# A stick-breaking attention loop: its head pairs, its values product and its gate in another order and layout

## The chip, the cores and the metric

The kernel runs on one core of one Trainium2 chip. The metric is the device time of one execution in microseconds (us), the median of the runs shown.

## The reference, cut to what matters

The program computes two blocks on 256 tokens of width 1024. The change lies in the first block's second layer, a stick-breaking attention with 16 heads of width 64, then its gated output projection.

```python
kv_in = rms_norm(x, kv_norm)
k_all, v_all = jnp.split(kv_in @ w_kv, 2, axis=-1)
k_sh = rms_norm(split_heads(k_all), k_norm); v_sh = split_heads(v_all)
q, z = jnp.split(rms_norm(x, b_norm) @ b_w_in, 2, axis=-1)
q = rms_norm(split_heads(q), b_q_norm)
# per head and block of 128 rows t, keys s before t:
logits = q @ k.T * SB_SCALE
log_keep = where(mask, log_sigmoid(-logits), 0)
later = reverse cumsum over s of log_keep, less log_keep
a = where(mask, exp(log_sigmoid(logits) + later), 0);  o = a @ v
x = x + (o * silu(z)) @ b_w_out
x = x + (p @ ple_w) * sigmoid(x @ ple_gate_w)
```

Since log_sigmoid(-l) is minus softplus(l), the kernel adds minus the sums of softplus to the logits in the same bank by a product with a triangle of -1, and one exponential gives the attention weights.

## The kernel before, in words

The whole program is one instruction stream per engine, joined by counting semaphores. `plan` lists every use of the eight banks of accumulator memory (PSUM) in TensorE's order, with the engine that empties it; `begin(name)` on TensorE waits until the use of that bank before is emptied, `filled(name)` on VectorE and ScalarE waits until TensorE has finished it. The order of work is the order in which the code of each engine is written.

**Large products.** A 1024 x 512 block of weights comes by DMA (SyncE's queue) into a ring of two slots, in two halves. ScalarE makes the rounded high part `whi` (`fill`, `refill`), VectorE the rest `wlo`, each of them for a half of 128 x 2048 elements, in three part buffers. So `refill(name, half)` fills what lies three halves ahead, and it can begin when TensorE has used the half of that name. `product` (L744) multiplies it: for each half of k and each of two token blocks t, four k of three matmuls (high x high, high x low, low x high; L735 to L737), the tokens stationary and 512 weight columns moving. It can call functions after the first t (`first`) and between the halves (`between`). k, v, q, the two blocks of z (`zb`) and `b_out` all go this way; k, q, v and zb have the norm's gain folded in by four shorter instructions per half (L1330, L1720).

**The order around the change.** TensorE does k, v (two blocks each), turns k (`turn`, L728: 128 x 128 transposes by a product with the identity), q, zb 0, and zb 1 with the turn of q between its halves. ScalarE empties z with Silu. Then comes the stick loop with nothing else beside it. It goes over pairs of heads j with a lag of two pairs (`LAG`): `stick_logits(j)` (L885 to L891: two heads at once on 64 rows of the array each, then masks in bf16), `stick_logs` of pair j-2 (L898, L901, L903: whole blocks by a matrix of -1, the triangle with the high part and with the low part), `stick_values` of pair j-3 (L912 to L914: the weights `a` stationary, 128 x 128, and 64 columns of v moving, three float32 matmuls a head). At j = 2 three of the four `ple` products (L844: float32, 512 columns moving) are put in, the fourth after the loop. ScalarE does, for one head at a time, |l| (L1465), exp (L1466), ln(1+.) (L1480) and the last exp (L1473). VectorE does the softplus (L2085), its rounded high part (L2090) and its low part (L2094), and the gate (L2100: outputs times z, by tokens). After the loop the gated output `h` is turned (`turn("o1")`), split in high (L1303) and low part (L1708), and `b_out` begins. Behind it the output adds to x, the gate product `gate1` follows, and then block two.

Of the kernel before, what the change touches and what calls it, by code (L numbers as in the profile page):

```python
# [41 lines left out]
LAG = 2  # L42
# [129 lines left out]
def plan():  # L172
# [19 lines left out]
    gemm(u, "v", 2, "a")  # L192
    turned(u, "k")
    gemm(u, "q", 2, "a")
    gemm(u, ("zb", 0), 1, "a")
    for k in range(4):
        u.add(("T", "q", k), "va"[k % 2], bank=2 + k)
    u.add((("zb", 1), 0, 0), "a", bank=6)
    u.add((("zb", 1), 0, 1), "a", bank=7)
    for j in range(NH // 2 + LAG + 1):  # L200
        for i in (2 * j, 2 * j + 1):
            if i < NH:
                u.add(("logits", i), "", bank=i % 6)
        if j == LAG:
            for n in range(3):
                u.add(("ple1", n // NT, n % NT), "v", bank=6 + n % 2)
        for i in (2 * (j - LAG), 2 * (j - LAG) + 1):
            if 0 <= i < NH:
                u.add(("loga", i), "a", bank=i % 6)
        for i in (2 * (j - LAG - 1), 2 * (j - LAG) - 1):  # L210
            if i >= 0 and i % 4 == 3:
                u.add(("stick_out", i // 4), "v", bank=6 + i // 4 % 2)
    u.add(("ple1", 1, 1), "a", bank=5)
    turned_in_two(u, "o1")
    rolled(u, "b_out", "x1", "v")
# [101 lines left out]
def loads(w):  # L317
# [21 lines left out]
    two("v", w_kv, D, "v")  # L339
    two("q", b_in, 0, "q")  # L340
    for nb in range(2):
        add(("zb", nb), [(0, cols(b_in, D + 512 * nb, D + 512 * nb + 512))], (("zb", nb), 0, 1))
    two("b_out", b_out, 0, "b_out")
# [32 lines left out]
def program(nc, w, out):  # L376
# [21 lines left out]
    with ExitStack() as ctx:  # L398
# [6 lines left out]
        ps = [ctx.enter_context(nc.psum_tensor(f"bank{i}", [P, 512], F32)) for i in range(8)]  # L405
# [4 lines left out]
        sp_hi = nc.alloc_sbuf_tensor_at("sp_hi", [P, 4, 384], F32R, offset=nc.sbuf_base)  # L410
        sp_lo = nc.alloc_sbuf_tensor_at("sp_lo", [P, 4, 384], F32R, offset=nc.sbuf_base + 4 * KC * S)
# [5 lines left out]
        hidT_lo = sb("hidT_lo", [P, 4, S], F32R)  # L417
        work = sb("work", [P, 12288])
        aux = sb("aux", [P, 5504])
# [66 lines left out]
        sp_high, sp_low = sem("sp_high"), sem("sp_low")  # L486
        hid_made, hid_high, hid_low = sem("hid_made"), sem("hid_high"), sem("hid_low")
# [29 lines left out]

        ident, tneg = const("ident"), const("tneg")
        q_tok, k_tok, v_tok, z_tok = (tok(2048 * n) for n in range(4))
        u_tok = q_tok  # L520
        p_tok = work[:, 8192:9216].rearrange("p (l t n) -> p l t n", l=2, t=NT)
# [5 lines left out]
        logs, sps, sticks = (aux[:, 1536 * n:1536 * n + 1536].rearrange("p (b n) -> p b n", b=4) for n in range(3))  # L527
# [167 lines left out]
        def _(pe):  # L695
# [48 lines left out]
            def product(stage, nb, name, width=512, turned_by=None, gelus=False, between=None, first=None, pieces=False,  # L744
                        amid=None):

                banks = [begin((stage, nb, t)) for t in range(NT)]
                for half in range(2):
# [4 lines left out]
                    for t in range(NT):  # L753
                        for kk in range(4):
# [3 lines left out]
                            if turned_by and nb == 0 and t == 0 and k % 2 == 0:  # L758
                                emptied(("T", turned_by, k // 2))
# [78 lines left out]
            def ple(l, nb, t):  # L838

                b = begin((f"ple{l}", nb, t))  # L840
                pe.wait_ge(ple_landed, 16 * (l + 1))
                emptied(("pT", l))
                for k in range(2):
                    last = pe.matmul(b[:, :], pT[:, l, k, t * P:(t + 1) * P],  # L844
                                     ple_rows[:, k, nb * 512:(nb + 1) * 512], start=(k == 0), stop=(k == 1))
                last.then_inc(pe_done, 1)

            def out_and_gate(l, stage, turned):

                for nb in range(2):  # L850
                    product(stage, nb, (stage, nb), turned_by=turned, between=(
                        lambda: turn(f"x{l}", x, units=(0, 1), ready=x_has(stage))) if nb else None)
# [14 lines left out]
            for stage in ("k", "v"):  # L867
                for nb in range(2):
                    product(stage, nb, (stage, nb), turned_by="kv" if stage == "k" else None, first=(
                        lambda: turn("kv", x, units=(2, 3), ready=x_gated(0))) if (stage, nb) == ("k", 0) else None)  # L870
            turn("k", k_tok, ready=lambda k: pe.wait_ge(heads_normed, 1 + k // 2))
            for nb in range(2):
                product("q", nb, ("q", nb), turned_by=None)
            product(("zb", 0), 0, ("zb", 0))
            product(("zb", 1), 0, ("zb", 1),
                    between=lambda: turn("q", q_tok, ready=lambda k: pe.wait_ge(heads_normed, 3 + k // 2)))
            pe.wait_ge(masks_ready, 5)
            def stick_logits(c):
# [15 lines left out]
            def stick_logs(n):  # L894

                b = bank(("loga", n))
                pe.wait_ge(sp_ready, n + 1)
                pe.matmul(b[:, P:S], allneg[:, :], sps[:, n % 4, S:S + P], start=False, stop=False,  # L898
                          skip_group_check=True)
                pe.wait_ge(sp_high, n + 1)  # L900
                pe.matmul(b[:, 0:384], tneg_r[:, :], sp_hi[:, n % 4, :], start=False, stop=False, skip_group_check=True)  # L901
                pe.wait_ge(sp_low, n + 1)
                pe.matmul(b[:, 0:384], tneg_r[:, :], sp_lo[:, n % 4, :], start=False, stop=True,  # L903
                          skip_group_check=True).then_inc(pe_done, 1)

            def stick_values(n):
                b = begin(("stick_out", n // 4)) if n % 4 == 0 else bank(("stick_out", n // 4))
                o = b[:, (n % 4) * P:(n % 4) * P + P]
                emptied(("loga", n))
                a = sticks[:, n % 4, :]  # L910
                vh = v_tok[:, :, n * HD:(n + 1) * HD]
                pe.matmul(o[:, 0:HD], a[:, 0:P], vh[:, 0, :], start=True, stop=True)  # L912
                pe.matmul(o[:, HD:P], a[:, P:S], vh[:, 0, :], start=True, stop=False)
                last = pe.matmul(o[:, HD:P], a[:, S:S + P], vh[:, 1, :], start=False, stop=True)  # L914
                if n % 4 == 3:
                    last.then_inc(pe_done, 1)

            for j in range(NH // 2 + LAG + 1):
                if j < NH // 2:
                    stick_logits(j)  # L920
                if j == LAG:
                    for n in range(3):
                        ple(1, n // NT, n % NT)
                for i in (2 * (j - LAG), 2 * (j - LAG) + 1):
                    if 0 <= i < NH:
                        stick_logs(i)
                for i in (2 * (j - LAG - 1), 2 * (j - LAG) - 1):
                    if i >= 0:
                        stick_values(i)
# [336 lines left out]
        def _(act):  # L1266
# [173 lines left out]
            for nb in range(2):  # L1440
                refill(("v", nb), 0)
                tokens_out("v", nb, v_tok, 1)
                if nb == 0:
                    refill(("v", 0), 1)
# [1055 lines left out]
```

## Time and profile before

| what | value |
|---|---|
| runs | 869.32, 869.88, 867.98 us (median 869.32) |
| profiled execution, span from first to last instruction | 866.2 us |
| its own time beside its span | the page has no other time for it than the span |
| TensorE busy | 851.7 us, 98% of the span |
| VectorE, ScalarE, GpSimd busy | 591.9, 441.4, 117.3 us |
| mean granted TensorE clock | 1.000 |
| stick loop, first L885 to first b_out matmul | 213.13 to 252.32 us |

Times in the timeline are the start and the duration of an instruction. Matmuls overlap, so that the distance from one start to the next is what one costs, not its duration. A float32 matmul shows as two records.

### The profile page before, as it was taken

Reading aid. Unit: us, or ns where it says so; the run is one execution under the profiler, and the core shown is the slowest. Engines: PE = TensorE matmul, PEld = TensorE weight load, DVE = VectorE, ACT = ScalarE, POOL = GpSimd, SP = SyncE. Lnnn points to the kernel's source line nnn. Section 1 sums busy time; section 2 is a strip of 40 time slices with the busy share of each in tenths; the row PEclk is TensorE's granted clock in tenths of the full one; section 3 lists DMA queues with packets and bytes.
Section 4 is the critical chain, followed back from the end, with each engine's and each line's share of the span. In section 5 each row is a group of like instructions: output and inputs, shape, how many; then the busy total and the mean of one; then the engine's idle time right before and its main releaser. Section 6 shows DMA issues by size and latency. Waiting matters only on the chain.

```text
span 866.2 us, 13480 instructions
## 1 busy us (share of the span) xinstructions
PE 851.7 (98%) x5659; PEld 737.0 (85%) x5659; DVE 591.9 (68%) x738; ACT 441.4 (51%) x591; POOL 117.3 (14%) x74
## 2 busy tenths in 40 slices
PE   8999999999999999999999999999989999999998
PEld 7887888888788887888988889997868999999996
DVE  5684677666756678888788788786975655555553
ACT  6644466556953656754553446443164644444441
POOL 0100001111000004123144344540000000000000
PEclk9999999999999999999999999999999999999999
DMA  9927645555004436226455565556976465555621
GB/s 332 372 75 246 239 146 196 194 194 184 11 22 154 160 98 244 97 97 210 157 198 167 207 231 195 209 190 140 282 265 235 151 210 182 188 190 194 194 98 48
DMA packets 68405, 155.96 MB, mean 180 GB/s; under 512 B 3145, under 2 KB 6954, under 8 KB 68346
## 3 DMA queue, kind: packets, MB, share of 16 engines
q1 hardware_dynamic: 65312, 146.80, 50.1%
q0 software_dynamic: 2224, 7.67, 2.6%
q10 hardware_dynamic: 810, 0.63, 0.5%
q8 instruction: 45, 0.74, 0.3%
q14 instruction: 14, 0.11, 0.0%
HBM read 146.70 MB, written 7.34 MB: 178 GB/s over the span
## 4 chain that ended last, share of the span: by engine, by line
PE 91%; DVE 6%; ACT 2%; issue 1%; DMA 0%; ACTq 0%; DVEq 0%
PE bank L735 19%; PE bank L736 19%; PE bank L737 19%; PE bank L1062 7%; PE bank L1064 7%; PE bank L1060 7%; PE bank L728 3%; PE bank L844 2%; PE bank L834 1%; PE bank L946 1%; PE bank L885 1%; DVE pT L1826 1%; PE bank L1133 1%; PE bank L1122 1%; DMA vrows<-in_vecs 0%
## 5 line engine op out<-in xcount | busy, mean ns | idle before, releaser
L1725 DVE TENSOR_TENSOR wlo<-ring,whi 128x2048 fp32r<-128x2048 f32 (+1 forms) x103 | 251.7, 2449 | 135.3 <-ACT whi L1334 135.0
L1334 ACT ACTIVATE whi<-ring 128x2048 fp32r<-128x2048 f32 (+1 forms) x104 | 198.4, 1909 | 208.3 <-PE bank L737 143.2
L735 PE MATMUL bank<-whi,hT 128*128 128x512 f32 (+1 forms) x512 | 201.6, 394 | 3.2 <-DVE wlo L1955 1.4
L737 PE MATMUL bank<-whi,hT 128*128 128x512 f32 (+1 forms) x512 | 198.8, 388 | 0.0
L736 PE MATMUL bank<-wlo,hT 128*128 128x512 f32 (+1 forms) x512 | 198.7, 388 | 0.0
L1060 PE MATMUL bank<-hT,whi 128*128 128x256 f32 x512 | 145.3, 284 | 0.0
L1062 PE MATMUL bank<-hT,whi 128*128 128x256 f32 x512 | 144.9, 283 | 0.0
L1064 PE MATMUL bank<-hT,wlo 128*128 128x256 f32 x512 | 144.8, 283 | 0.0
L735 PEld LDWEIGHTS bank<-whi,hT 128*128 128x128 f32 x512 | 96.1, 188 | 25.0 <-issue 2.7
L737 PEld LDWEIGHTS bank<-whi,hT 128*128 128x128 f32 x512 | 96.1, 188 | 19.6
L736 PEld LDWEIGHTS bank<-wlo,hT 128*128 128x128 f32 x512 | 96.2, 188 | 19.0 <-issue 0.5
L1060 PEld LDWEIGHTS bank<-hT,whi 128*128 128x128 f32 x512 | 98.2, 192 | 0.6
L1062 PEld LDWEIGHTS bank<-hT,whi 128*128 128x128 f32 x512 | 98.2, 192 | 0.5
L1064 PEld LDWEIGHTS bank<-hT,wlo 128*128 128x128 f32 x512 | 98.2, 192 | 0.0
L735 PE MATMUL bank<-whi,hidT_hi 128*128 128x512 f32 x224 | 88.0, 393 | 0.0
L736 PE MATMUL bank<-wlo,hidT_hi 128*128 128x512 f32 x224 | 87.4, 390 | 0.0
L737 PE MATMUL bank<-whi,hidT_lo 128*128 128x512 f32 x224 | 87.2, 389 | 0.0
L1720 DVE SCALAR_TENSOR_TENSOR wlo<-ring,vcols,whi 128x512 fp32r<-128x512 f32 x64 | 43.8, 745 | 20.6 <-ACT whi L1330 20.6
L1330 ACT ACTIVATE whi<-ring,vcols 128x512 fp32r<-128x512 f32 x64 | 40.9, 711 | 19.3 <-PE bank L737 17.0
L735 PEld LDWEIGHTS bank<-whi,hidT_hi 128*128 128x128 f32 x224 | 42.1, 188 | 9.7 <-issue 1.2
L737 PEld LDWEIGHTS bank<-whi,hidT_lo 128*128 128x128 f32 x224 | 42.1, 188 | 9.0
L736 PEld LDWEIGHTS bank<-wlo,hidT_hi 128*128 128x128 f32 x224 | 42.1, 188 | 8.2
(296 smaller groups left out, 1026.9 us busy)
## 6 DMA issues: line engine op xcount, KB each, us to landing
ring<-in_w_ff SPq DMA_DIRECT2D x64, 1024.0 KB, 5.3
ring<-in_ple_gate_w SPq DMA_DIRECT2D x8, 1024.0 KB, 5.0
ring<-in_w_kv SPq DMA_DIRECT2D x8, 1024.0 KB, 5.0
ring<-in_b_w_in SPq DMA_DIRECT2D x8, 1024.0 KB, 5.0
ring<-in_a_w_in SPq DMA_DIRECT2D x7, 1024.0 KB, 13.1
ring<-in_w_in SPq DMA_DIRECT2D x6, 1024.0 KB, 5.8
ring<-in_w_glu SPq DMA_DIRECT2D x6, 1024.0 KB, 10.1
ring<-in_a_w_out SPq DMA_DIRECT2D x4, 1024.0 KB, 5.7
```

What stands on the lines that cost most here:

```text
L728: last = pe.transpose(b[0:width, cc * S + t * P:cc * S + t * P + P], src[:, t, c * width:(c + 1) * width], ident)
L735: pe.matmul(bank_cols, high[:, at[0], at[1]], w_high, start=first, stop=False)
L736: pe.matmul(bank_cols, high[:, at[0], at[1]], w_low, start=False, stop=False)
L737: return pe.matmul(bank_cols, low[:, at[0], at[1]], w_high, start=False, stop=last)
L844: last = pe.matmul(b[:, :], pT[:, l, k, t * P:(t + 1) * P], ple_rows[:, k, nb * 512:(nb + 1) * 512], start=(k == 0), stop=(k == 1))
L1060: pe.matmul(b[:, at:at + S], w_high[:, kk, cols], hT_hi[:, k, :], start=k == 0 and at == 0, stop=False, skip_group_check=True)
L1062: pe.matmul(b[:, at:at + S], w_high[:, kk, cols], hT_lo[:, k, :], start=False, stop=False, skip_group_check=True)
L1064: last = pe.matmul(b[:, at:at + S], w_low[:, kk, cols], hT_hi[:, k, :], start=False, stop=k == KC - 1, skip_group_check=True)
L1330: ins = act.activation(whi[at][:, n], ring[:, slot[name], cols][:, n], ACT.Copy, scale=gain(gained[name[0]], 4 * (g % 2) + kk))
L1334: act.activation(whi[at], raw_rows(g), ACT.Copy).then_inc(high_made, 1)
L1720: ins = dve.scalar_tensor_tensor(out=wlo[at][:, n], in0=ring[:, slot[name], cols][:, n], scalar=gain(gained[name[0]], 4 * (g % 2) + kk), i ...
L1725: dve.tensor_tensor(wlo[at], raw_rows(g), whi[at], ALU.subtract).then_inc(low_made, 1)
```

## The change

- **Order.** v moves behind q and z: TensorE does k, q, z, then v. The stick loop's first pairs run between the halves of v's two products; its last sums and values run inside the first block of `b_out` (after its first t, and between its halves). The ple products go one half at a time, one in each of six steps.
- **Pairs.** ScalarE and VectorE handle both heads of a pair in one instruction of 128 x 768 instead of two of 128 x 384; for this the eight banks become one tensor, so that two neighbours can be read at once. softplus is written over `logs`.
- **Values stationary.** 64 columns of v are the stationary operand and `a` moves, with 256 and 128 columns, the two heads of a pair into partitions 0 to 63 and 64 to 127 of a bank. The output comes out with features on the partitions, as `b_out` needs it, so `turn("o1")` is gone.
- **Gate transposed.** z is computed transposed as well: `turned_product` has 128 x 128 weight blocks stationary and 256 columns of tokens moving. The norm's factor per token, which lay in Silu's scale, is now a row: `rows_of_rstd` multiplies two diagonals by a matrix of -1, VectorE copies it out and scales z by it, ScalarE then does Silu in place.
- **Split of the gated output.** `oz_split` (ScalarE) and `oz_low` (VectorE) make high and low part per quarter while the loop runs.

```diff
@@ plan and tensor engine @@
-LAG = 2
+PAIR_BANKS = (0, 4, 2)
+PLE_STEPS = {2: 7, 4: 6, 6: 7}
...
+            def rows_of_rstd():
+                b = begin("rows")
+                pe.wait_ge(diag_ready, NT)
+                for t in range(NT):
+                    last = pe.matmul(b[:, t * P:(t + 1) * P], allneg[:, :], diag[:, t, :], start=True, stop=True)
+                last.then_inc(pe_done, 1)
+
+            def turned_product(name, between=None):
...
+                            pe.matmul(to, w_high[:, kk, cols], hT_hi[:, k, :], start=k == 0 and at == 0, stop=False,
+                                      skip_group_check=True)
+                            pe.matmul(to, w_high[:, kk, cols], hT_lo[:, k, :], start=False, stop=False,
+                                      skip_group_check=True)
+                            last = pe.matmul(to, w_low[:, kk, cols], hT_hi[:, k, :], start=False, stop=k == KC - 1,
+                                             skip_group_check=True)
...
+                for o, vh, a in sides:
+                    pe.matmul(o, vh[:, 0, :], a[:, 0:S], start=True, stop=False, skip_group_check=True)
+                for o, vh, a in sides:
+                    last = pe.matmul(o[:, P:S], vh[:, 1, :], a[:, S:384], start=False, stop=True, skip_group_check=True)
...
-            for j in range(NH // 2 + LAG + 1):
...
-            ple(1, 1, 1)
-            turn("o1", h, ready=lambda k: emptied(("stick_out", k)))
-            out_and_gate(1, "b_out", "o1")
-
+            def sums_behind_logits(i):
+                stick_sums(i)
+                if i + 2 < NH // 2:
+                    stick_logits(i + 2)
+                stick_sums_low(i)
+
+            product("v", 0, ("v", 0), between=lambda: stick_logits(0))
+            stick_logits(1)
+            product("v", 1, ("v", 1), between=lambda: sums_behind_logits(0))
+            for i in range(1, NH // 2 - 1):
+                sums_behind_logits(i)
+                ple(1, (i - 1) // 4, (i - 1) // 2 % 2, ks=((i - 1) % 2,))
+                stick_values(i - 1)
+
+            def last_sums():
+                stick_sums(NH // 2 - 1)
+                stick_sums_low(NH // 2 - 1)
+                stick_values(NH // 2 - 2)
+
+            def last_values():
+                stick_values(NH // 2 - 1)
+                ple(1, 1, 1)
+
+            out_and_gate(1, "b_out", "o1", first=last_sums, amid=last_values)
@@ scalar engine @@
+            refill(("v", 0), 0)
+            stick_abs(0)
+            stick_logarithms(0)
+            tokens_out("v", 0, v_tok, 1)
+            refill(("v", 0), 1)
+            stick_abs(1)
+            stick_logarithms(1)
+            refill(("v", 1), 0)
+            stick_exp(0)
+            stick_abs(2)
+            stick_logarithms(2)
+            tokens_out("v", 1, v_tok, 1)
+            for i in range(1, NH // 2):
+                if i + 2 < NH // 2:
+                    stick_abs(i + 2)
+                stick_exp(i)
+                if i + 2 < NH // 2:
+                    stick_logarithms(i + 2)
+                if i in (3, 5, 7):
+                    oz_split((i - 3) // 2)
             copy_out(("ple1", 1, 1), pl_tok[1][:, 1, 512:D])
-            turned_high("o1", None)
-            refill(("zb", 1), 1)
+            oz_split(3)
+            refill(("v", 1), 1)
             refill(("b_out", 0), 0)
@@ vector engine @@
+            softplus(7)
+            oz_low(1)
+            ple_out(1, 0)
+            gated(2)
+            oz_low(2)
+            gated(3)
+            oz_low(3)
+            refill(("v", 1), 1)
             refill(("b_out", 0), 0)
```

## Rows read from the trace of the kernel before

**Rows 1.** The page: engines busy, the chain that ended last, one costly group.
```profile
PE 851.7 (98%) x5659; PEld 737.0 (85%) x5659; DVE 591.9 (68%) x738; ACT 441.4 (51%) x591; POOL 117.3 (14%) x74
PE 91%; DVE 6%; ACT 2%; issue 1%; DMA 0%; ACTq 0%; DVEq 0%
L1334 ACT ACTIVATE whi<-ring 128x2048 fp32r<-128x2048 f32 (+1 forms) x104 | 198.4, 1909 | 208.3 <-PE bank L737 143.2
```

**Rows 2.** Windows: length, busy us of each engine, granted clock, DMA share, GB/s.
```profile
168.00:206.00 38.00, 38.00 (x170) 31.43 (x169) 26.41 (x34) 22.59 (x35) 6.67 (x2) 1.00 0.57 190
227.39:231.06 3.67, 3.67 (x33) 3.44 (x32) 2.82 (x7) 3.57 (x10) 0.00 (x0) 1.00 0.02 4
```

**Rows 3.** Timeline of weight loads (PEld), one step of the loop.
```profile
227.39 0.30 PEld L885 LDWEIGHTS bank<-work 64*128 64x128 f32 x4
228.25 0.10 PEld L890 LDWEIGHTS bank<-bf 128*128 128x128 bf16 x1
...
228.43 0.30 PEld L898 LDWEIGHTS bank<-aux,allneg 128*128 128x128 f32 x2
...
229.51 0.36 PEld L912 LDWEIGHTS bank<-work,aux 128*128 128x128 f32 x2
...
230.69 0.30 PEld L914 LDWEIGHTS bank<-work,aux 128*128 128x128 f32 x2
231.06 0.30 PEld L885 LDWEIGHTS bank<-work 64*128 64x128 f32 x4
```

**Rows 4.** Timeline: neighbours in a product with 512 columns moving.
```profile
207.82 0.40 PE L736 MATMUL bank<-wlo,hT 128*128 128x512 f32 x1
208.05 0.39 PE L737 MATMUL bank<-whi,hT 128*128 128x512 f32 x1
```

**Rows 5.** Timeline: neighbours in a product of block two with 256 columns moving.
```profile
453.08 0.28 PE L1060 MATMUL bank<-hT,whi 128*128 128x256 f32 x1
453.20 0.28 PE L1062 MATMUL bank<-hT,whi 128*128 128x256 f32 x1
```

**Rows 6.** Timeline of block two: float32 matmuls on four column tiles.
```profile
615.72 1.95 PE L1200 MATMUL bank<-spare,work 128*32 128x128 f32 x64
```

**Rows 7.** Waits of TensorE between 124 and 300 us.
```profile
PE bank L885 <- ACT aux L1473: 0.6, 1, 0.6
PE bank L728 <- DVE x L2002: 0.3, 1, 0.3
```

**Rows 8.** Timeline of the loop's end and of the start of b_out.
```profile
248.33 1.94 PE L844 MATMUL bank<-ple_rows,pT 128*128 128x512 f32 x4
...
250.11 1.91 PE L728 MATMUL bank<-cst,h 128*128 128x128 f32 x16
...
250.31 0.60 ACT L1281 ACTIVATE work<-bank 128x512 f32<-128x512 f32 x1 [3.91 <-PE bank L844]
...
252.32 0.47 PE L735 MATMUL bank<-whi,hT 128*128 128x512 f32 x1 [0.31 <-DVE hT L1708]
```

**Rows 9.** Timeline of VectorE: the next weight split behind the turned output.
```profile
254.70 2.29 DVE L1725 TENSOR_TENSOR wlo<-ring,whi 128x2048 fp32r<-128x2048 f32 x1 [0.53 <-ACT whi L1334]
```

**Rows 10.** Groups by line, 213 to 250.2 us: count, busy, mean ns, idle before.
```profile
L1466 ACT ACTIVATE aux<-aux 128x384 f32<-128x384 f32 x16 | 8.4, 524 | 0.5
L2085 DVE SCALAR_TENSOR_TENSOR aux<-bank,aux 128x384 f32<-128x384 f32 x16 | 8.1, 549 | 3.9 <-ACT aux L1480 3.9
L1480 ACT ACTIVATE aux<-aux 128x384 f32<-128x384 f32 x16 | 7.4, 507 | 0.0
L1473 ACT ACTIVATE aux<-bank 128x384 f32<-128x384 f32 x16 | 7.1, 480 | 2.5 <-PE bank L903 2.3
L2090 DVE CAST sp_hi<-aux 128x384 fp32r<-128x384 f32 x16 | 4.9, 350 | 0.0
L2100 DVE TENSOR_TENSOR h<-bank,work 128x512 f32<-128x512 f32 x4 | 2.7, 683 | 2.7 <-PE bank L914 2.7
```

More of the change, by code:

```diff
@@ L745, in product @@
                         amid=None):
-                banks = [begin((stage, nb, t)) for t in range(NT)]
+                banks = {}
                 for half in range(2):
@@ L874, in _ @@
-            product(("zb", 0), 0, ("zb", 0))
-            product(("zb", 1), 0, ("zb", 1),
-                    between=lambda: turn("q", q_tok, ready=lambda k: pe.wait_ge(heads_normed, 3 + k // 2)))
+            def rows_of_rstd():
+                b = begin("rows")
+                pe.wait_ge(diag_ready, NT)
+                for t in range(NT):
+                    last = pe.matmul(b[:, t * P:(t + 1) * P], allneg[:, :], diag[:, t, :], start=True, stop=True)
+                last.then_inc(pe_done, 1)
@@ new lines, in turned_product @@
+            def turned_product(name, between=None):
+                banks = [begin((name, 0, n)) for n in range(2)]
+                for half in range(2):
+                    g = 2 * order[name] + half
+                    w_high, w_low = part_views(g, 4, 512)
+                    pe.wait_ge(low_made, g + 1)
+                    for c in range(4):
+                        cols = slice(c * P, (c + 1) * P)
+                        at = S * (c % 2)
+                        to = banks[c // 2][:, at:at + S]
+                        for kk in range(4):
+                            k = 4 * half + kk
+                            pe.matmul(to, w_high[:, kk, cols], hT_hi[:, k, :], start=k == 0 and at == 0, stop=False,
[4 more added lines that the diff above has]
+                                             skip_group_check=True)
+                        if half and c % 2:
+                            last.then_inc(pe_done, 1)
+                        elif half == 0 and c == 3:
+                            last.then_inc(first_used, 1)
+                    if between and half == 0:
+                        between()
@@ new lines, in _ @@
+            for nb in range(2):
+                product("k", nb, ("k", nb), turned_by="kv", first=None if nb else (
+                    lambda: turn("kv", x, units=(2, 3), ready=x_gated(0))))
+            for nb in range(2):
+                product("q", nb, ("q", nb))
+            rows_of_rstd()
+            turn("k", k_tok, ready=lambda k: pe.wait_ge(heads_normed, 1 + k // 2))
+            turned_product(("zb", 0))
+            turned_product(("zb", 1),
+                           between=lambda: turn("q", q_tok, ready=lambda k: pe.wait_ge(heads_normed, 3 + k // 2)))
@@ L906, in stick_values @@
[L906 to L915, printed above, removed]
-                    last.then_inc(pe_done, 1)
@@ L918, in _ @@
[L918 to L929, printed above, removed]
@@ L930, in _, with stick_sums @@
-            ple(1, 1, 1)
-            turn("o1", h, ready=lambda k: emptied(("stick_out", k)))
-            out_and_gate(1, "b_out", "o1")
+            def stick_sums(c):
+                pair = [bank(("loga", 2 * c + odd)) for odd in range(2)]
+                at = 2 * (c % 2)
+                pe.wait_ge(sp_ready, c + 1)
+                for odd, b in enumerate(pair):
+                    pe.matmul(b[:, P:S], allneg[:, :], logs[:, at + odd, S:S + P], start=False, stop=False,
+                              skip_group_check=True)
+                pe.wait_ge(sp_high, c + 1)
+                for odd, b in enumerate(pair):
+                    pe.matmul(b[:, 0:384], tneg_r[:, :], sp_hi[:, at + odd, :], start=False, stop=False,
+                              skip_group_check=True)
```

297 lines of the change are left out of this document (176 added, 121 removed).

## The prediction

> **What bounds the kernel now.** I read the page first, then the windows around the stick loop, then one step of it in the timeline, then TensorE's waits. The page has TensorE busy 98% of the span and on 91% of the chain that ended last [rows 1]. So only two things can shorten the kernel: fewer TensorE microseconds, or the 2% in which it stands still. The clock was 1.00 both in the large products and in the loop [rows 2], so no time can come back from it. A step of the loop (one pair of heads) takes 3.67 us; in it TensorE is busy 3.67 us, ScalarE 3.57 and VectorE 2.82 [rows 2]. The loop is thus bound by TensorE, with ScalarE one tenth of a microsecond behind. That matters: "software-pipelined into the neighbours" fills gaps, and there are hardly any gaps. The waits show a single stop of 0.6 us in the loop [rows 7], where the first logits after the three ple products wait for the first exponential. What can be won must come from the matmuls themselves.
>
> The step splits by where the weight loads start [rows 3]: logits 227.39 to 228.43 (1.04, of it 0.86 the float32 products up to 228.25 and 0.18 the masks), sums 228.43 to 229.51 (1.08), values 229.51 to 231.06 (1.55).
>
> **Values stationary.** Before, a head takes three float32 matmuls of 64 moving columns behind 128 x 128 stationary ones, six records a head, and 1.55 us a pair. After, a pair has four matmuls, two with 256 and two with 128 moving columns, the two heads on separate halves of the array's columns. The price depends on whether the two halves run at once. The nearest rows: the logits move the same columns (256 and 128 a head, float32, two heads on separate halves of the rows) and take 0.86 us a pair [rows 3]. And the tap products of block two, on four column tiles, do 64 records of 128 columns in 1.95 us [rows 6], 0.030 us a record. A four-k float32 product alone: the ple product, 4 records of 512 columns, starts at 248.33 and the next thing at 250.11, 1.78 us, or 0.445 per 512 columns [rows 8], so a record of 128 columns costs 0.11 alone. Column tiles thus ran at nearly four at a time. I take 0.86 for a pair; the saving is 0.69 a pair, 8 x 0.69 = 5.5 us. Bounds: with both heads at once and nothing around them 768 columns become 384 x 2 records x 0.445/512 = 0.67 (saving 7.0); one head after the other it is 1.33 (saving 1.8).
>
> More changes between array shapes come with it: per pair two before (into and out of the 64-row logits), four after. From the last values load (230.69, plus the 0.22 at which the loads follow each other) to 231.06 is 0.15 us of dead time [rows 3], which I take as the price of a change. Two more in eight pairs, with some of it already inside the 0.86: 8 x 0.15 = 1.2 us; bounds 0 and 2.4.
>
> The Trainium skill's TensorEngine Tiling (Array Packing), section Key Properties, says that changing the tiling mode, not just the tile, drains TensorE. This trace agrees as far as the 0.15 us go; by that rule alone each of the 16 added changes costs something, and the sum has it.
>
> **No turn of the output.** From the end of ple at 250.11 to the first b_out matmul at 252.32 are 2.21 us: 16 transposes and then the wait for high and low part [rows 8]. All of it goes: 2.2 us.
>
> **The stop at the first exponential** (0.6 us, [rows 7]) goes, since the first pairs have v's halves between them. Half a product of 512-column matmuls is 24 x 0.23 [rows 4] = 5.5 us. Pair 0 needs from its logits to its softplus |l|, exp and ln on ScalarE and three VectorE instructions, some 5 us, and ScalarE also has two splits of 2 to 2.9 us and the emptying of v in this stretch; the sums of pair 0 come 1.5 products after the logits' first half, about 12 us later. Covered. Saved: 0.6.
>
> **Transposed z.** A block was 48 matmuls at 0.227 us (the pitch of [rows 4], over long runs) = 10.9 us. It becomes 96 with 256 columns, whose pitch in block two is 0.12 us [rows 5] = 11.5 us. Two blocks: +1.3 us. The form and the operands (weights stationary, tokens moving) are those of the row. As an upper bound I take half the row's duration of 0.28, 0.14 us: 13.4 us a block, +5.1 for both. The rows of rstd: four records of 128 columns plus the change of what is loaded, +0.5 us (0.44 to 1).
>
> **Order.** k, q, z, v in place of k, v, q, z is the same work. Does a split come late? In the large products ScalarE is busy 22.6 of 38 us and VectorE 26.4 of 38 [rows 2], DMA 0.57. I put down the three splits ahead, the norms, the turns and z's new VectorE scaling (four instructions of some 0.69 us, [rows 10]) one after another: the low part of v's first half comes at about 188 us, needed at 193; those of the later halves have 3 to 6 us. Cost nothing; the cover is these 3 us.
>
> **The loop on the other engines.** TensorE's step becomes sums 1.08 + logits 1.04 + half a ple 0.88 + values 0.86 + 0.15 = 4.0 us, six times. ScalarE: 384 columns take 0.48 to 0.52 [rows 10], 512 take 0.60 [rows 8], 2048 take 1.91 [rows 1]; the slope is 0.85 ns a column, so 768 take about 0.82. Four a step with hand-offs: 3.45, and the split of the output (0.6) every second step: 3.75. VectorE: 0.93 + 0.55 + 0.93, and in every second step ple_out, the gate and the low part at 0.69 each or less: 3.4. Latency: from a pair's logits to its sums ScalarE has at most 3.3 us of work, with the exponential of two pairs before among it, and VectorE 0.93 to the first and 2.4 to the last sum, 4.4 in all; TensorE comes back after two steps less the logits, over 6 us. So TensorE stays the bound, by a quarter of a microsecond against ScalarE.
>
> **Tail.** In b_out, the last quarter needs: values of pair 7, gate 0.69, ScalarE's split, VectorE's low part. ScalarE has the copy of the last ple product in front of this split, and that product ends 1.78 us after the values. So from the values' end 1.78 + 0.1 + 0.6 + 0.6 + 0.1 + 0.7 = 3.9 us pass, while TensorE has ple (1.78) and two k of six (1.36) = 3.1. A stop of 0.8 us, and some tenths at quarter 1 behind softplus(7). I take 1.0 (bounds 0 and 3).
>
> **The sum.** 5.5 + 2.2 + 0.6 = 8.3 saved; 1.3 + 0.5 + 1.2 + 1.0 = 4.0 added; net 4.3 us. The rest of the kernel follows TensorE and moves forward as a whole. The span of 866.2 becomes 861.9; the median lies 3.1 us above the span, and I leave that as it is: 869.3 - 4.3 = 865.0 us.
>
> **Rivals.**
> - *The two heads don't run at once.* Values then take 1.33 instead of 0.86, 8 x 0.47 = 3.8 us dearer: 868.8, which is no change. For it: the trace shows float32 concurrency only for rows 64 x 2 and for column tiles of 32. Against it: [rows 6].
> - *Nothing stands in the way.* Values at 0.67 (1.5 better), switches free (1.2), no stop in the tail (1.0): 861.3. For it: weight loads of 64 columns are shorter, which may pay for the changes.
> - *ScalarE becomes the bound, and the time is worse than before.* It is in order, and b_out's second block is now split behind the last `oz_split`. I get its low part at 258.2 against a need at 258.9; before, it was made at 257.0 [rows 9] for a need at 263.2. So every microsecond by which ScalarE is late after the loop goes to TensorE. If a 768-column instruction over two banks saved nothing over two of 384 and had its hand-offs exposed (1.1 us), ScalarE's step is 4.4 + 0.15 + 0.3 = 4.85, 0.85 over TensorE's: seven steps give 6 us, less 4.3, and 0.7 more at the split: 871.7. It decides from 0.9 us an instruction. Against it: the slope between 512 and 2048 columns.
> - *The change doesn't overlap as it says:* b_out waits for the last values after all. The last pair's chain in the open is 5 us on both engines: 869 to 870.
>
> **How the numbers follow.** Forecast and its neighbourhood (862.5 to 867) 0.58; nothing in the way 0.14; heads serial 0.13; ScalarE the bound 0.10; no overlap 0.05. A measurement of this kernel tells 0.2% (1.7 us) from no change. Faster takes the first two and a part of the third and last: 0.75. Same: 0.14. Slower: 0.11. The range goes from 860.8 to 868.9: it leaves out the slow rivals and a little at the fast end.
>
> **What would show it.** Right: no transposes that read h between the loop and b_out; values of a pair at 0.7 to 0.9 us from load to load; z's matmuls at 0.12; steps of 3.9 to 4.1 us with TensorE waiting for nobody; one wait of about 1 us in b_out on a low part. Wrong: pairs of values at 1.3; TensorE waiting for ScalarE's exponential or for softplus in the loop; a wait for the split weights at b_out's second block or at v's first; z's matmuls above 0.13.

## The result: slower, and where the time went

| what | before | after |
|---|---|---|
| median of the runs | 869.3 us | 876.2 us |
| span of the profiled execution | 866.2 us | 873.3 us |

The ratio is 1.0086, with a 95% interval of 1.0074 to 1.0098. The forecast was 4.3 us less; it came to 6.9 us more.

The page of the kernel after has these two lines in the places of [rows 1]: engines busy, then the shares of the chain that ended last.

```profile
PE 851.9 (98%) x5711; PEld 734.0 (84%) x5711; DVE 595.3 (68%) x717; ACT 437.6 (50%) x559; POOL 117.1 (13%) x74
PE 89%; DVE 6%; ACT 3%; issue 1%; DMA 0%; ACTq 0%; DVEq 0%
```

TensorE is as busy as before, and the span is 7.1 us longer. So it either stands still for longer, or works more slowly somewhere. The waits of TensorE between 120 and 310 us of the kernel after (line, releaser, us in total, times, longest) answer this; they stand against [rows 7]:

```profile
PE bank L928 <- issue: 6.8, 1, 6.8
PE bank L768 <- DVE hT L2246: 0.6, 1, 0.6
PE bank L761 <- DVE x L2127: 0.3, 1, 0.3
```

The stop of 0.6 us at the first exponential is gone, as forecast. A new one of 6.8 us stands ahead of L928, the first matmul of the transposed z. Its releaser is "issue": the profile has no engine for it. The reader has to find it. In TensorE's timeline of the kernel after, the stop lies between the turn of k (L761) and z:

```profile
165.76 0.61 PE L912 MATMUL bank<-sig,allneg 128*128 128x128 f32 x4
166.20 1.91 PE L761 MATMUL bank<-cst,work 128*128 128x128 f32 x16
174.89 0.55 PE L928 MATMUL bank<-hT,whi 128*128 128x256 f32 x1 [6.78 <-issue]
175.24 0.42 PE L930 MATMUL bank<-hT,whi 128*128 128x256 f32 x1
```

In VectorE's timeline of the same stretch, one instruction ends 0.10 us before TensorE starts again:

```profile
163.49 2.73 DVE L1845 SCALAR_TENSOR_TENSOR wlo<-ring,vcols,whi 128x512 fp32r<-128x512 f32 x4
167.03 1.23 DVE L2167 TENSOR_TENSOR work<-work,rsh 128x1024 f32<-128x1024 f32 x1 [0.80 <-POOL rsh L2553]
169.13 2.74 DVE L1845 SCALAR_TENSOR_TENSOR wlo<-ring,vcols,whi 128x512 fp32r<-128x512 f32 x4 [0.88 <-ACT whi L1428]
171.78 1.22 DVE L2159 TENSOR_TENSOR aux<-work 128x1024 f32<-128x1024 f32 x1
...
174.29 0.17 DVE L2161 TENSOR_SCALAR msh<-ssh 128x16 f32<-128x16 f32 x1
174.37 0.42 DVE L2192 COPY sig<-bank 128x256 f32<-128x256 f32 x1
```

L2192 is the copy of the row of rstd out of its bank, ended at 174.79. TensorE had made that row by 166.4. The copy waited 8 us in VectorE's order, behind the scaling of q's first half, a weight split and the sums of squares of q's second half (L2159 to L2161). The weights of z, the reason one would look for first, were there: both halves of its first block were split before 166.3 (L1845, the second of them from 163.49). The plan of the banks explains it: `rows` takes bank 7, and `turned_product` of z's block 0 asks for its banks 6 and 7 both at its start. So its first matmul waits for a copy of a result that it doesn't read.

The windows of the kernel after (columns as in [rows 2]) show a second loss right behind it:

```profile
168.10:174.89 6.79, 0.01 (x1) 0.03 (x1) 5.85 (x10) 2.45 (x6) 0.35 (x1) 0.77 0.63 217
174.89:178.70 3.81, 3.81 (x18) 3.81 (x19) 1.47 (x4) 0.00 (x0) 2.55 (x1) 0.52 0.38 145
178.70:184.00 5.30, 5.30 (x47) 5.30 (x46) 0.00 (x0) 1.42 (x3) 0.00 (x0) 1.00 0.01 3
```

After the stop the mean granted clock is 0.52 for 3.8 us, which is nearly all at the lower level (1.2 GHz), and 1.00 (2.4 GHz) behind it. Up to 178.45 the matmuls came every 0.21 us instead of every 0.12, about 1.5 us in all. In the prediction the clock was written off ("no time can come back from it"); it could go the other way.

A third part lies far behind the change. The turn of x between the halves of b_out's second block starts 5.8 us later than before (274.73 against 268.90), a turn in the first MLP block 7.0 us later (419.57 against 412.62), and the span ends 7.1 us later. Between them is a wait that the kernel before does not have, in TensorE's waits of the kernel after from 272 us on:

```profile
PE bank L1158 <- DVE x L1881: 0.9, 1, 0.9
```

L1158 is the first matmul of the MLP, L1881 the add of w_o's output to x. `plan` hands out banks in rotation wherever none is named. Up to the turn ahead of w_o the kernel after takes 11 banks fewer in this way than the kernel before, so the counter stands three banks back in the ring of eight. In the kernel before, the first MLP block's banks had last held w_o's first block and a turn; now they had held w_o's second block, whose add to x VectorE does late.

### The profile page after: what moved, and what is told of

Same layout as the page of the kernel before. It is cut to its first block, busy times and chain, and to the rows that moved or that the text cites. A ratio compares the mean times of both kernels' runs of the same rounds, so it can differ in the third digit from the quotient of the medians.

```text
span 873.3 us, 13523 instructions
## 1 busy us (share of the span) xinstructions
PE 851.9 (98%) x5711; PEld 734.0 (84%) x5711; DVE 595.3 (68%) x717; ACT 437.6 (50%) x559; POOL 117.1 (13%) x74
## 4 chain that ended last, share of the span: by engine, by line
PE 89%; DVE 6%; ACT 3%; issue 1%; DMA 0%; ACTq 0%; DVEq 0%
PE bank L768 18%; PE bank L769 17%; PE bank L770 17%; PE bank L1158 7%; PE bank L1160 7%; PE bank L1162 7%; PE bank L761 2%; PE bank L883 2%; PE bank L928 1%; PE bank L930 1%; PE bank L932 1%; PE bank L871 1%; DVE hT L1833 1%; PE bank L1044 1%; PE bank L960 1%
## 5 line engine op out<-in xcount | busy, mean ns | idle before, releaser
L768 PE MATMUL bank<-whi,hT 128*128 128x512 f32 (+1 forms) x480 | 190.0, 396 | 3.7 <-DVE wlo L2080 1.5
L770 PE MATMUL bank<-whi,hT 128*128 128x512 f32 (+1 forms) x480 | 186.5, 388 | 0.0
L769 PE MATMUL bank<-wlo,hT 128*128 128x512 f32 (+1 forms) x480 | 186.4, 388 | 0.0
L1158 PE MATMUL bank<-hT,whi 128*128 128x256 f32 x512 | 145.4, 284 | 0.9 <-DVE x L1881 0.9
L768 PEld LDWEIGHTS bank<-whi,hT 128*128 128x128 f32 x480 | 90.1, 188 | 25.4 <-issue 3.5
L770 PEld LDWEIGHTS bank<-whi,hT 128*128 128x128 f32 x480 | 90.1, 188 | 18.5
L769 PEld LDWEIGHTS bank<-wlo,hT 128*128 128x128 f32 x480 | 90.2, 188 | 17.8 <-issue 0.7
L1158 PEld LDWEIGHTS bank<-hT,whi 128*128 128x128 f32 x512 | 98.2, 192 | 1.8 <-DVE x L1881 1.3
L1845 DVE SCALAR_TENSOR_TENSOR wlo<-ring,vcols,whi 128x512 fp32r<-128x512 f32 x64 | 43.8, 747 | 27.0 <-ACT whi L1428 27.0
```

The source lines that it names most:

```text
L768: pe.matmul(bank_cols, high[:, at[0], at[1]], w_high, start=first, stop=False)
L769: pe.matmul(bank_cols, high[:, at[0], at[1]], w_low, start=False, stop=False)
L770: return pe.matmul(bank_cols, low[:, at[0], at[1]], w_high, start=False, stop=last)
L1158: pe.matmul(b[:, at:at + S], w_high[:, kk, cols], hT_hi[:, k, :], start=k == 0 and at == 0, stop=False, skip_group_check=True)
L1845: ins = dve.scalar_tensor_tensor(out=wlo[at][:, n], in0=ring[:, slot[name], cols][:, n], scalar=gain(gained[name[0]], 4 * (g % 2) + kk), i ...
```

## Experiments

Each run has its ratio to the kernel before on the same chip, whose medians there were 868.4 to 868.6 us; in the measurement of the result above it was 869.3. So a difference between the medians of two runs can be off by some tenths. Also, in the S5 stage of block two, from 600 to 640 us, each profile shows other waits (r5's has one of 3.3 us with "issue" as its releaser, others one of 0.4 to 0.8 us for DMA). Small differences are therefore also read from **the stretch** of the change alone: from the turn of x ahead of k to the turn of x between the halves of b_out's second block. It is 144.65 us long in the kernel before (124.25 to 268.90) and 150.71 in the kernel after (124.02 to 274.73).

**r1: rows in another bank.**

```diff
-    u.add("rows", "v")
+    u.add("rows", "v", bank=4)
+    u.turn += 1
```

> The kernel after, with one edit: the small product that makes the row of rstd (rows) writes bank 4 instead of bank 7. Theory A (bank): the new 6.8 us stop ahead of the first transposed z product comes from its second bank, 7, which it asks for at its start and which VectorE has yet to empty of rows, behind a weight split and the head means. Then the stop goes, and with it the half clock of the first 16 matmuls behind it (16 x 0.10 = 1.5 us): span 873.3 - 8.3 = 865.0, median about 867.9. Rival B (weights): the stop is a wait for the split weights of z, whose matmul stands behind it; then nothing moves, 876. Rival C (the stop only moves to the turn of q or to z's second block, since VectorE is as late as before): 870 to 876.

(`turn` is the counter of the rotation; moved on by one, it leaves every other use its bank.) Measured: 867.66 us, ratio to before 0.9993 (0.9984 to 1.0003). That is 8.5 us less than the kernel after by the medians and 8.6 in the stretch (142.10 us), from one bank number. In r1's timeline z follows the turn of k at once:

```profile
166.48 1.91 PE L762 MATMUL bank<-cst,work 128*128 128x128 f32 x16
168.15 0.36 PE L929 MATMUL bank<-hT,whi 128*128 128x256 f32 x1
```

Rivals B and C fall: no weight was late, and the stop did not move.

**r2: the same bank, an earlier copy.** VectorE's copy of rows moves up, from behind the second head means.

```diff
             half_scale(q_tok, 0)
+            b = filled("rows")
+            dve.tensor_copy(neg_rows, b[:, 0:S]).then_inc(dve_emptied, 1)
             refill(("q", 1), 1)
...
             half_means(q_tok, 1)
-            b = filled("rows")
-            dve.tensor_copy(neg_rows, b[:, 0:S]).then_inc(dve_emptied, 1)
```

> The kernel after, with bank 7 kept for rows, but VectorE copies it out one weight split and the head means earlier (right after the scaling of q's first half). Theory A: TensorE would wait until about 168.8 instead of 174.9, so 6.1 us and the 1.5 us of half clock come back: median about 868.6. Rival B (weights): 876. If the bank is the cause, this and the other bank for rows must give nearly the same time by two different ways.

Measured: 868.35 us, ratio 0.9999 (0.999 to 1.0007). The stop of 6.8 us is down to 0.6. The two ways meet within 0.7 us (0.8 in the stretch, 142.92): what TensorE waited for was this copy, through the bank.

**r4: work in the stop.** 28 float32 products of 128 x 128 ahead of z's block 0.

```diff
+            pe.wait_ge(act_emptied, u.emptied(("q", 0, 1)))
+            for _ in range(28):
+                pe.matmul(ps[4][:, 0:P], allneg[:, :], allneg[:, :], start=True, stop=True, skip_group_check=True)
             turned_product(("zb", 0))
```

> The kernel after with 28 small float32 products of 128 columns (6.2 us, results unused) in the place of most of the stop. Theory A: the stop itself stays, as VectorE sets it, but the granted clock stays at its upper level, so that only the 1.5 us come back: about 874.7. Rival: the slow first matmuls behind the stop (0.21 instead of 0.12 us) come from something else than the idle time, such as the weights just written; then 876.2.

Measured: 874.5 us, ratio 1.0069 (1.0054 to 1.0083). TensorE's timeline of r4 around the filled stop:

```profile
168.74 6.42 PE L950 MATMUL bank<-allneg 128*128 128x128 f32 x56
175.68 0.35 PE L928 MATMUL bank<-hT,whi 128*128 128x256 f32 x1 [0.53 <-issue]
175.87 0.28 PE L930 MATMUL bank<-hT,whi 128*128 128x256 f32 x1
175.99 0.28 PE L932 MATMUL bank<-hT,wlo 128*128 128x256 f32 x1
```

z starts as late in the stretch as in the kernel after, but at 0.12 us a matmul from the start. The stretch is 149.12 us long, 1.6 less than the kernel after's (1.7 less by the medians). So 1.6 us of the loss were the clock after the idle time, and not fresh weights.

**r3: the rotation set right behind the attention too.** r1, and

```diff
+    u.turn += 3
     turned_in_two(u, "o2")
```

> Bank 4 for rows, and three banks skipped in the rotation ahead of the turn of o2, so that everything behind uses the banks that it used in the kernel before. Theory D: the other 1.1 us of the loss (w_o to the first MLP block, far behind the change) comes from the rotation of banks, which the change shifts by three: the first MLP block then waits for a late add to x of w_o's second block. Then 1.1 us less than with bank 4 alone: about 866.8, and no wait of the MLP's first matmul for x. Rival E: that time is VectorE or DMA being late for another reason; then the same as with bank 4 alone, 867.9.

Measured: 866.57 us, ratio 0.9984 (0.9971 to 0.9998), 1.1 us less than r1. The MLP's wait for x is gone, and from the turn in b_out to the turn in the MLP r3 takes 143.78 us, r1 144.89 and the kernel before 143.72.

**r7: the other side.** The kernel before, with one line at the same place.

```diff
+    u.turn -= 3
     turned_in_two(u, "o2")
```

> The kernel before with one edit: the rotation of banks is set back by three ahead of the turn of o2, which gives the blocks behind it the banks of the kernel after (same work, same order). Theory D: the first MLP block waits for the late add to x; 1.1 us slower than before, about 869.5. Rival: the 1.1 us belong to something else of the change, and this kernel is the same as before, 868.4.

Measured: 869.62 us, ratio 1.0015 (1.0006 to 1.0024). From turn to turn it takes 144.87 us. In its waits of TensorE, from 380 to 440 us, the wait turns up, in a kernel with none of the change:

```profile
PE bank L1061 <- DVE x L1757: 0.9, 1, 0.9
```

So the loss is placed: 6.8 us of stop, 1.6 of clock, 1.1 of rotation, together 9.5 of the 9.6 us from 876.2 to 866.6. What is left is the change as it was meant, and it gains 1.8 us by the medians, 2.55 in the stretch (142.10 in r3 against 144.65 us). Forecast were 4.3.

**r8: the first pairs not inside v.** r3 with v's two blocks whole, then the logits of pairs 0 and 1, on all engines (TensorE's part is shown; the plan, ScalarE and VectorE follow the same order).

```diff
-            product("v", 0, ("v", 0), between=lambda: stick_logits(0))
-            stick_logits(1)
-            product("v", 1, ("v", 1), between=lambda: sums_behind_logits(0))
+            product("v", 0, ("v", 0))
+            product("v", 1, ("v", 1))
+            stick_logits(0)
+            stick_logits(1)
+            sums_behind_logits(0)
...
```

> r3 with v's two blocks whole and the first pairs' logits and sums behind them on all engines: the other part of the pipelining undone. Theory H: the loop's fill lies open. From the first logits to its first sums ScalarE and VectorE need about 5 us, of which TensorE covers 2.4 with the logits of pairs 1 and 2, and the exponential of pair 0 stands behind the logarithms of pair 1: 4 to 6 us more than r3, 870.5 to 872.5. Rival (as in the kernel before, where other work fills the start): under 2 us more, 868.5 or less. This prices what the interleaving is worth beside the new stops.

Measured: 871.33 us, ratio 1.0032 (1.0022 to 1.0042), 4.8 us more than r3 (4.7 in the stretch), as theory H had it. TensorE's waits of r8 from 120 to 300 us:

```profile
PE bank L976 <- DVE aux L2223: 2.5, 1, 2.5
PE bank L769 <- DVE hT L2249: 0.6, 1, 0.6
PE bank L762 <- DVE x L2130: 0.3, 1, 0.3
PE bank L961 <- ACT aux L1582: 0.2, 1, 0.2
```

The stop at the first sums (L976) is 2.5 us. Most of the remainder is not in this list, since it is the clock again. The window behind the stop:

```profile
219.80:223.00 3.20, 3.20 (x15) 2.37 (x16) 3.10 (x5) 1.38 (x2) 0.00 (x0) 0.55 0.00 0
```

At a granted clock of 0.55 the high part of the first sums and the logits behind it take 3.51 us (219.80 to 223.31), where r3's in the loop take 2.06 (228.88 to 230.94). Some 0.5 us stay open. So the interleaving at v is worth its place: without it this kernel is slower than the one before.

**r6: the last pair not inside b_out.** r3 with this edit.

```diff
-            out_and_gate(1, "b_out", "o1", first=last_sums, amid=last_values)
+            last_sums()
+            last_values()
+            out_and_gate(1, "b_out", "o1")
```

> r3 with the last pair's sums and the last two pairs' values and the last ple product all ahead of b_out, not inside its first block: one part of the pipelining undone. The prediction's view (the rival of no overlap): the last pair's chain lies open, 3 to 5 us more than r3, 870 to 871.5. Rival G, from r3's rows: the chain's cover is then the whole first half of b_out (5.4 us) for the low part that is needed in the second half; only the wait of the last values for the last exponential stays (0.5 us), and r3's stop of 1.1 us and the array's changes inside b_out go: 0.5 to 1.1 us less than r3, about 865.8.

Measured: 865.51 us, ratio 0.9961 (0.9949 to 0.9973), 1.1 us less than r3 by the medians, 0.7 in the stretch (141.43). This half of the pipelining costs time. In the middle of b_out's block the last values have, by the prediction's own count, 3 us of cover for a chain of 4; ahead of the block they have its whole first half. TensorE's waits of r6 from 120 to 300 us show that the stop on the low part is gone, and one of another kind, the values of pair 6 for VectorE's copy of a ple product out of their bank:

```profile
PE bank L1004 <- DVE work L2237: 0.6, 1, 0.6
PE bank L763 <- DVE x L2131: 0.3, 1, 0.3
```

**r5: inside b_out, but the split ahead of the copy.** r3 with ScalarE's `oz_split(3)` ahead of the copy of the last ple product.

```diff
-            copy_out(("ple1", 1, 1), pl_tok[1][:, 1, 512:D])
             oz_split(3)
+            copy_out(("ple1", 1, 1), pl_tok[1][:, 1, 512:D])
```

> The kernel with both bank fixes (r3), and on ScalarE the last split of the gated output (oz_split(3)) ahead of the copy of the last ple product instead of behind it. Theory F: the stop in b_out's first block (0.55 us ahead of k = 6, and the slow k = 4 and 5 in front of it, some 1.1 us together) is the chain values, gate, copy of ple, split, low part; without the copy the low part comes 1.3 us earlier, and the stop goes: about 0.9 us less than r3 (866.6), so 865.7. Rival: VectorE's low part or the gate holds it anyway: no change.

Measured: 865.5 us, ratio 0.997 (0.996 to 0.998), 1.1 us less than r3 by the medians, 0.9 in the stretch (141.21). TensorE's waits in this stretch are down to the 0.3 us for x. Both ways of giving the last chain its cover come to the same.

**r9: both stops of the tail away.** r6, the last ple product ahead of the last pair's values, and VectorE copying and gating before the low part of quarter 1.

```diff
-                stick_values(NH // 2 - 1)
                 ple(1, 1, 1)
+                stick_values(NH // 2 - 1)
...
-            oz_low(1)
             ple_out(1, 0)
             gated(2)
+            oz_low(1)
             oz_low(2)
```

> r6 (both bank fixes, last pair ahead of b_out) with the last ple product ahead of the last pair's values, and VectorE copying ple out and gating before it makes the low part of quarter 1. r6 had one stop of 0.6 us, the values of pair 6 waiting for VectorE's copy of the ple product out of their bank. Expected: 0.2 to 0.6 us less than r6 (865.5), so about 865.2 beside a before of 868.5. Rival: the stop is only moved to the ple product, which now waits for the gate in its bank: the same as r6.

Measured: 865.48 us, ratio 0.9968 (0.9956 to 0.998): the same as r6. Its stretch is 141.18 us long against r6's 141.43, and TensorE's only wait in it is the 0.3 us for x. The 0.25 us can't be seen in the medians. r5, r6 and r9 all beat both kernels; r6 is the simplest and has the lowest ratio.

**r10: values twice.** Each pair's four values matmuls are issued twice in a row.

```diff
+                for again in range(2):
                     for o, vh, a in sides:
                         pe.matmul(o, vh[:, 0, :], a[:, 0:S], start=True, stop=False, skip_group_check=True)
                     for o, vh, a in sides:
                         last = pe.matmul(o[:, P:S], vh[:, 1, :], a[:, S:384], start=False, stop=True, skip_group_check=True)
```

> r3 with the four values matmuls of each pair issued twice in a row, same operands, same banks, same result: what a pair costs with no change of the array's shape between. If the two heads run at once, a pair is 2 x 384 columns at 0.22 ns a column and record, 0.64 to 0.67 us: 8 x 0.65 = 5.2 us more than r3 (866.6), 871.8. Then of the 0.80 and the 0.32 by which the sums grew (1.40 against 1.08) 0.47 us a pair are the changes of shape, not the values. Rival: with weight loads not hidden the pair itself costs 0.80: 6.4 us more, 873.0, and the changes cost 0.3.

Measured: 871.2 us, ratio 1.0034 (1.0022 to 1.0046), 4.6 us more than r3 by the medians, 5.1 in the stretch. (The "0.22 ns a column and record" of the expectation is a slip: 0.445 us for 512 columns is 0.87 ns, and its 0.64 to 0.67 us go by that.) TensorE's timeline of r10, one pair:

```profile
227.98 0.65 PE L1005 MATMUL bank<-aux,work 128*64 128x256 f32 x4
228.46 0.39 PE L1007 MATMUL bank<-aux,work 128*64 128x128 f32 x4
228.68 0.60 PE L1005 MATMUL bank<-aux,work 128*64 128x256 f32 x4
229.11 0.39 PE L1007 MATMUL bank<-aux,work 128*64 128x128 f32 x4
229.43 0.71 PE L977 MATMUL bank<-aux,allneg 128*128 128x128 f32 x4
```

From 229.43 the next step's L977 is at 234.32, 4.89 us, against 4.24 in r3: the second copy costs 0.65. The bare pair is thus just under the lowest of the forecast's bounds (0.67), while in its place it takes 0.80. At its start 256 columns take 0.48 instead of 0.43, and from its last matmul to the next shape 0.32 instead of 0.22.

**r11: head by head.** Each head's two matmuls together, instead of alternating.

```diff
                 for o, vh, a in sides:
                     pe.matmul(o, vh[:, 0, :], a[:, 0:S], start=True, stop=False, skip_group_check=True)
-                for o, vh, a in sides:
                     last = pe.matmul(o[:, P:S], vh[:, 1, :], a[:, S:384], start=False, stop=True, skip_group_check=True)
```

> r3 with the heads of a pair one after the other (256 and 128 columns of the first, then of the second) instead of alternating. Theory: the heads overlap because neighbours in the stream lie on different halves of the array's columns; one by one the second head's first matmul can still run beside the first head's last, so a part is kept: a pair costs 0.80 + 0.2 to 0.5, 2 to 4 us more than r3 (866.6), 868.6 to 870.6. If nothing overlapped even as it is, no change: 866.6. It gives the size of the prediction's rival (heads not at once).

Measured: 867.12 us, ratio 0.9989 (0.9976 to 1.0002). The expectation missed: the medians lie 0.5 us apart, and in the trace a pair still takes 0.81 us (232.03 to 232.84) and a step 4.25. By the expectation's own words that would mean that nothing overlapped. It needed another run.

**r12: one half twice.** Behind the four matmuls the first head's two are issued twice more: r10's extra columns, all on one half of the array's columns.

```diff
+                for again in range(2):
+                    for o, vh, a in sides[:1]:
+                        pe.matmul(o, vh[:, 0, :], a[:, 0:S], start=True, stop=False, skip_group_check=True)
+                        last = pe.matmul(o[:, P:S], vh[:, 1, :], a[:, S:384], start=False, stop=True, skip_group_check=True)
```

> r3 with, behind the four values matmuls of each pair, the first head's two issued twice more (same result): as many extra columns as in the kernel with values twice, but all on one half of the array's columns. There the extra pair cost 0.645 us a step, and the order of the two heads made no difference. Theory I (two halves at once): on one half alone the same columns take 2 x 384 x 0.00174 us = 1.33 us a pair; 8 x 1.33 = 10.6 us more than r3, 877. Rival J (a float32 matmul behind 64 stationary columns simply costs half, nothing runs at once): 0.65 a pair, 5.2 us more, 871.8. This decides whether the saving of the values came from the concurrency, as the prediction took it.

Measured: 876.14 us, ratio 1.0094 (1.0078 to 1.0111), 9.6 us more than r3 by the medians and 10.3 in the stretch, 1.2 to 1.3 us a pair, where r10's cost 0.65. TensorE's timeline of r12:

```profile
229.24 0.59 PE L1009 MATMUL bank<-aux,work 128*64 128x256 f32 x2
229.67 0.38 PE L1010 MATMUL bank<-aux,work 128*64 128x128 f32 x2
229.89 0.59 PE L1009 MATMUL bank<-aux,work 128*64 128x256 f32 x2
230.32 0.38 PE L1010 MATMUL bank<-aux,work 128*64 128x128 f32 x2
```

One head alone takes 0.65 us (229.24 to 229.89), as long as both heads in r10. So the two heads run at once, and the order in which they are issued doesn't matter. Rival J falls, and with it the prediction's rival of heads one after the other.

## Why the prediction was wrong, point by point

**Where it failed: "Order. ... Cost nothing; the cover is these 3 us."** This step asked only whether a weight split comes late. It never asked what TensorE needs for z's start beside the weights: the two banks. The row of rstd was priced as a product (+0.5 us), but neither the bank that it fills nor the copy that empties it stands anywhere in the working. The plan had the answer ahead of any run (rows in bank 7, z's second bank 7), and the order of VectorE's code shows what stands ahead of the copy. The step's price of 0 was 6.8 us, and 1.6 of clock on top.

**"The rest of the kernel follows TensorE and moves forward as a whole"** failed too: 1.1 us for a shifted rotation of banks, 140 us behind the change. r7 shows it in the kernel before by itself.

**None of the rivals named it.** The rival on the slow side, ScalarE as the bound at 871.7, was wrong in its place: ScalarE is busy 3.08 us of a step of 4.24 in r3.

**The step of the loop was mis-sized: the sums, put at no change.** The parts of r3's step stand in TensorE's timeline, against [rows 3] and, for the kernel before, the starts of the matmuls in the same step:

```profile
228.88 0.71 PE L977 MATMUL bank<-aux,allneg 128*128 128x128 f32 x4
229.35 0.60 PE L981 MATMUL bank<-sp_hi,tneg_r 128*128 128x384 f32 x2
229.88 0.70 PE L962 MATMUL bank<-work 64*128 64x256 f32 x4
...
230.94 0.59 PE L989 MATMUL bank<-sp_lo,tneg_r 128*128 128x384 f32 x2
231.37 1.02 PE L885 MATMUL bank<-ple_rows,pT 128*128 128x512 f32 x2
232.32 0.65 PE L1004 MATMUL bank<-aux,work 128*64 128x256 f32 x4
232.80 0.39 PE L1006 MATMUL bank<-aux,work 128*64 128x128 f32 x4
```

```profile
227.40 0.70 PE L885 MATMUL bank<-work 64*128 64x256 f32 x4
...
228.49 0.44 PE L898 MATMUL bank<-aux,allneg 128*128 128x128 f32 x2
...
229.69 0.33 PE L912 MATMUL bank<-work,aux 128*128 128x64 f32 x2
...
231.06 0.49 PE L885 MATMUL bank<-work 64*128 64x256 f32 x2
```

The first fence is r3, the second the kernel before. Values with their changes of shape: 1.37 us before, 0.80 in r3 (232.32 to the next L977 at 233.12), 0.57 less, where the forecast had 0.69 less 0.15 = 0.54. This held, though both its parts were off: the 1.55 before was read from weight loads, which start ahead of their matmuls (by the matmuls' starts values and sums are 1.37 and 1.20, not 1.55 and 1.08). Sums: 1.20 before, 1.00 + 0.43 = 1.43 in r3, where the forecast had no change. Logits: 1.09 and 1.06. Half a ple: 0.95, not 0.88. So a step takes 4.24 us against a forecast of 4.0. For six whole steps and two without a part that is 1.5 to 1.9 us, about the 1.75 by which the stretch's gain of 2.55 fell short of 4.3.

Of the 0.23 us on the sums most is the cut: the logits now stand between the products with the high part (L981) and those with the low part (L989). For the last two pairs no logits are left to put there. In r6 the sums of the first of them are these:

```profile
241.67 0.60 PE L981 MATMUL bank<-sp_hi,tneg_r 128*128 128x384 f32 x2
242.11 0.51 PE L989 MATMUL bank<-sp_lo,tneg_r 128*128 128x384 f32 x2
242.46 1.02 PE L885 MATMUL bank<-ple_rows,pT 128*128 128x512 f32 x2
```

They take 0.44 + 0.35 = 0.79 us, the same products in r3's whole step 0.53 + 0.43 = 0.96. This is read from rows; no run has the cut undone in the whole steps.

The rule of the TensorEngine Tiling (Array Packing) page of the Trainium skill, section Key Properties, that a changed mode drains TensorE, thus had more weight than the forecast gave it. These traces agree with it: 0.32 us from the last values matmul to the next shape, where 0.22 pass between two in the same shape (r10).

**What held.** The turn of the output went, 2.2 us. The stop at the first exponential went, 0.6. Values: the two heads at once (r10, r12). Transposed z: 0.12 us a matmul at full clock, as the +1.3 us had it. The row of rstd: 0.44 us (165.76 to 166.20). Instructions of 768 columns on ScalarE: 0.80 to 0.85 us against 0.82 (r3). TensorE as the bound of the step, with no wait in it. The stop in b_out on the low part: 0.6 us in the waits and 0.9 in the stretch when it is removed (r5), against 0.8 to 1.0.

**Priced the wrong way round.** "b_out waits for the last values after all" was put at 4 to 5 us dearer; undoing this overlap gave 0.7 us back (r6, in the stretch).

## What to carry to other kernels

When a step is moved or a small one added, put down for each instruction of the bound engine not only its operands but the buffer that it writes: who used it last, on which engine that use is emptied, and what stands ahead of that in the engine's order. Where buffers are handed out in rotation, an added or removed use shifts every later one, so compare the plan of before and after to the end of the program. Overlap is worth what it covers: at the loop's start it brought 4.7 us, a stop and the clock behind it; at its end, put into the middle of a block with a chain behind it, it cost 0.7.

## What the runs showed of the hardware that was not expected

- After 6.8 us with TensorE idle the granted clock was 0.52 for the next 3.8 us; with the idle time filled by small products it stayed at 1.00, and 1.6 us came back (r4). Behind r8's stop of 2.5 us it was 0.55 for 3.2 us.
- Two float32 products with 64 stationary columns, on separate halves of the array's columns, (256 and 128 columns moving a head) take 0.65 us together, as long as one alone; and this doesn't depend on their being issued alternately (r10 to r12).
